# Late expert rows scaled before they are scattered, and the expert order changed, in a mixture-of-experts step

## What was changed

The one-hot matrices are built before the first multiply, with their positions and weights kept in the tile of the sigmoids, and the only count of onehots_done now comes behind them. Ranks 3 and 4, no longer 2 and 4, get the 1 added to their order key. The held rows are multiplied by gate2 on VectorE (late_y, in the buffer of set 2) before the scattering products, the last part straight from PSUM; two more loads bring gate2 in halves. The joined rows are multiplied by gate2 and added to the residual ahead of the scattered rows, whose addition is now the last. The order of join, turn_over and weigh depends on the last expert's number of passes.

```diff
-            pe.wait_ge(S("onehots_done"), 2)
+            pe.wait_ge(S("onehots_done"), 1)
...
-            pe.wait_ge(S("evacuated"), turn(PASSES, LAST))
             for part in range(2):
                 for t in range(NT):
+                    pe.wait_ge(S("held_scaled"), 2 * part + min(t, 1) + 1)
                     for h in range(2):
                         late_part(part, t, h)
-            pe.wait_ge(S("last_held"), 1)
             for t in range(NT):
+                pe.wait_ge(S("last_scaled"), min(t, 1) + 1)
...
             last_pass(PREV - 1, 1)
+            for h in range(2):
+                act.dma_start(g2halves[HALF * h:HALF * h + HALF],
+                              modd[5][:, h * 512:h * 512 + 512].partition_broadcast(HALF)).then_inc(S("g2_in"), 16)
...
-            weigh(0)
-            act.wait_ge(S("written"), 32 * turn(PASSES, PREV))
-            act.wait_ge(S("downed"), turn(PASSES, LAST) + 1)
-            A(ystage[:, 2, :], bank[4][:, :], ACT.Copy).then_inc(S("last_held"), 1)
-            weigh(1)
-            weigh(2)
+                for t in range(NT):
+                    weigh(t)
...
-            for r in (2.0, 4.0):
+            for r in (3.0, 4.0):
                 v(stt(turn_key, rank, r, turn_key, ALU.is_equal, ALU.add))
...
-            marks, held = r1.rearrange(flat), vecT[:, 0:48]
+            marks, held = r1.rearrange(flat), sig.rearrange(flat)
...
+            dve.wait_ge(S("tri_done"), 3)
+            for part in range(3):
+                for t in range(NT):
+                    one, two, n = tri[:, 0:HALF], tri[:, HALF:P], 6 * part + t
+                    d(ts(one, count_row, held[:, 18 + n:19 + n], held[:, n:n + 1], ALU.is_equal, ALU.mult))
+                    v(ts(two, count_row, held[:, 21 + n:22 + n], held[:, n + 3:n + 4], ALU.is_equal, ALU.mult))
+                    one, two = (x.unsqueeze(1).broadcast_to([P, 2, HALF]) for x in (one, two))
+                    v(tt(onehots[part][:, t, :].rearrange("p (h j) -> p h j", h=2), one, two, ALU.add))
             dve.sem_inc(S("onehots_done"), 1)
-            dve.wait_ge(S("tri_done"), 3)
             multiply(0)
             sorted_copy(0)
...
-            matrices(1)
-            matrices(2)
-            matrices(0)
-            dve.sem_inc(S("onehots_done"), 1)
             with dve.Fori(0, NE - 1) as e:
...
+            def scale_prev():
+                dve.wait_ge(S("g2_in"), 48)
+                dve.wait_ge(S("evacuated"), turn(PASSES, PREV) + 1)
+                for g in range(2):
+                    tt(late_y[:, 0, g, :], ystage[:, 0, :], g2halves[:, g, :], ALU.mult).then_inc(S("held_scaled"), 1)
...
             with dve.Else():        # the last expert has at most 64 rows
+                dve.wait_ge(S("g2_in"), 48)
+                join(0)
                 skip_last(1)
                 turn_over(turn(PASSES, LAST))
-
-            join(0)
+                scale_prev()
+
+            dve.wait_ge(S("evacuated"), turn(PASSES, LAST))
+            for g in range(2):
+                tt(late_y[:, 1, g, :], ystage[:, 1, :], g2halves[:, g, :], ALU.mult).then_inc(S("held_scaled"), 1)
             join(1)
-            dve.wait_ge(S("g2_in"), 16)
-            finish(0, 1)
+            dve.wait_ge(S("downed"), turn(PASSES, LAST) + 1)
+            for g in range(2):
+                tt(late_y[:, 2, g, :], bank[4][:, :], g2halves[:, g, :], ALU.mult).then_inc(S("last_scaled"), 1)
             join(2)
-            finish(1, 2)
-            finish(2, 3)
+            for t in range(NT):
+                dve.wait_ge(S("late_added"), t + 1)
+                dve.wait_ge(S("join_step"), 3 * t + 3)
+                x2 = X[:, t, :].rearrange("p (h c) -> p h c", h=2)
+                tt(x2, x2, late_bank(t), ALU.add).then_inc(S("x2_done"), 1)
```

More of the change, by code:

```diff
@@ L175, in build @@
         fnw = view(slot(2), D)
+        g2halves = view(slot(2) + 1024, 2, 512)
+        late_y = view(slot(6), 3, 2, 512)
         late_T = view(slot(2) + 2048, 3, NT, P)
@@ L205, in build @@
         dt1, dt2 = small(2, 2, GP), small(2, 2, GP)
-        scratch = view(cur[0], P)
         pt1, pt2 = small(2, 2, GP), small(2, 2, GP)
@@ L818, in late_part @@
                 half = slice(HALF * h, HALF * h + HALF)
-                return mm(late_bank(t)[:, h, :], late_T[half, part, t, :], ystage[half, part, :],
+                return mm(late_bank(t)[:, h, :], late_T[half, part, t, :], late_y[half, part, min(t, 1), :],
                           start=(part == 0), stop=(part == 2))
-            pe.wait_ge(S("onehots_done"), 2)
+            pe.wait_ge(S("onehots_done"), 1)
             for i in range(3 * NT):
@@ L1191, in _ @@
                     gate_last()
+                    weigh(0)
+                    weigh(1)
                     gate(turn(1, LAST))
@@ L1196, in _ @@
                     skip_last(2)
+                    weigh(2)
             with act.Else():
@@ L1702, in _ @@
                 to_next(e)
+            def scale_prev():
[3 more added lines that the diff above has]
+                    tt(late_y[:, 0, g, :], ystage[:, 0, :], g2halves[:, g, :], ALU.mult).then_inc(S("held_scaled"), 1)
             def join(t):
+                n = 3 * t
                 dve.wait_ge(S("weighed"), t + 1)
@@ L1708, in join @@
                 stt(y0, y1, wts[:, 3 + t:4 + t], y0, ALU.mult, ALU.add).then_inc(S("join_step"), 1)
[L1710 to L1720, removed]
+                dve.wait_ge(S("join_step"), n + 1)
+                tt(y0, y0, g2rows[:, min(t, 1), :], ALU.mult).then_inc(S("join_step"), 1)
+                dve.wait_ge(S("join_step"), n + 2)
+                tt(X[:, t, :], X[:, t, :], y0, ALU.add).then_inc(S("join_step"), 1)
             def skip_last(done):
```

## The program it belongs to

```python
def _moe(h, router_w, router_b, w_gate, w_up, w_down):
    ...
    gates = jnp.sum(jax.nn.one_hot(expert, N_EXPERTS) * w[..., None], axis=1)
    hg = jnp.einsum('td,edf->tef', h, w_gate)          # D_EXPERT = 512
    hu = jnp.einsum('td,edf->tef', h, w_up)
    act = jax.nn.silu(hg) * hu * gates[..., None]
    return jnp.einsum('tef,efd->td', act, w_down)

    x = x + gate2 * moe_out.reshape(x.shape)           # gate2: one row for context, one for latent
    y = _rmsnorm(x, final_norm_w)
```

## Where the time went without the edit

| what | value |
|---|---|
| profiled execution: its own time / its span | 547.45 / 545.7 us |
| PE / DVE / ACT busy, share of the span | 86% / 44% / 27% |
| DMA, mean over the span | 302 GB/s |
| expert passes on TensorE, 21 in all, by place 0 to 15 | 2 1 2 1 1 1 1 3 1 1 2 1 1 1 1 1 |
| start of one pass to the start of the next in one expert (388.92 to 399.74) | 10.82 us |
| the nine one-hot matrices on VectorE (lines 1691 to 1694) | 282.67 to 290.73 us |
| last expert's w_up lands, its second half of gate begins | 507.35, 507.39 us |
| VectorE's last instruction ends | 542.64 us |

### One profiled run, no edit

The page is one execution under the profiler, slowest core; times in us unless marked ns, Lnnn a source line. Parts: engine busy times, 40 slices in busy tenths (PEclk is TensorE's granted clock), DMA queues, the critical chain, the costliest instruction groups (busy, mean ns, idle before and its releaser), DMA issues. The chain is left out here.

```text
span 545.7 us, 8907 instructions
## 1 busy us (share of the span) xinstructions
PE 470.6 (86%) x3241; PEld 230.4 (42%) x3242; DVE 238.7 (44%) x589; ACT 147.9 (27%) x284; POOL 102.3 (19%) x182
## 2 busy tenths in 40 slices
PE   2788989899969999982888999999998999999960
PEld 1125669655559644462352333233333333333320
DVE  2698994999963300766664101111011101111067
ACT  3545794532147610231030010100001100111242
POOL 3000150988870203500500000000000000000400
PEclk9977999999999999985799999999999999999995
DMA  8992046449497999110797999999999999999922
GB/s 286 340 401 98 1 154 216 165 166 343 140 390 290 347 410 415 73 70 1 272 415 284 380 422 386 392 420 417 418 421 419 407 416 420 417 420 421 409 89 115
DMA packets 42475, 164.62 MB, mean 302 GB/s; under 512 B 3242, under 2 KB 4010, under 8 KB 32580
## 3 DMA queue, kind: packets, MB, share of 16 engines
q1 hardware_dynamic: 35440, 144.22, 67.3%
q10 hardware_dynamic: 4580, 11.91, 5.6%
q0 software_dynamic: 2416, 7.98, 3.8%
HBM read 152.76 MB, written 11.34 MB: 301 GB/s over the span
## 5 line engine op out<-in xcount | busy, mean ns | idle before, releaser
L728 PE MATMUL psum<-arena 128*64 128x512 f32 x672 | 149.1, 595 | 14.0 <-PEq L760 11.0
L728 PEld LDWEIGHTS psum<-arena 128*64 128x64 f32 x672 | 49.7, 137 | 99.5 <-issue 95.0
L741 PE MATMUL psum<-arena 128*64 128x512 f32 x336 | 76.1, 593 | 1.9 <-DVE arena L1594 1.6
L1589 DVE TENSOR_TENSOR arena<-arena,psum 128x256 f32<-128x256 f32 x21 | 8.8, 421 | 140.0 <-ACT arena L1056 140.0
L1862 POOL DMA_INDIRECT arena<-sorted_outputs,src_u x6 | 5.7, 951 | 243.8 <-DMA sorted_outputs<-arena 242.3
L741 PEld LDWEIGHTS psum<-arena 128*64 128x64 f32 x336 | 25.9, 137 | 48.0 <-issue 47.5
L656 PE MATMUL psum<-arena 128*128 128x512 f32 x96 | 41.6, 593 | 0.0
L1056 ACT ACTIVATE arena<-psum 128x256 f32<-128x256 f32 x21 | 8.0, 383 | 121.4 <-PE psum L728 121.4
L1076 ACT ACTIVATE arena<-psum 128x512 f32<-128x512 f32 x19 | 11.3, 597 | 59.8 <-PE psum L741 59.8
L656 PEld LDWEIGHTS psum<-arena 128*128 128x128 f32 x96 | 18.1, 190 | 22.1 <-issue 21.8
L1584 DVE COPY arena<-arena 128x512 f32 (+1 forms) x32 | 13.5, 423 | 30.8 <-DVEq L1602 24.8
(11 more groups left out here) (337 smaller groups left out, 645.8 us busy)
## 6 DMA issues: line engine op xcount, KB each, us to landing
arena<-in_w_gate SPq DMA_DIRECT2D x32, 1024.0 KB, 13.4
arena<-in_w_up SPq DMA_DIRECT2D x32, 1024.0 KB, 16.3
arena<-in_w_down SPq DMA_DIRECT2D x16, 2048.0 KB, 14.5
arena<-in_w_mod SPq DMA_DIRECT2D x12, 2048.0 KB, 12.5
arena<-in_w_in SPq DMA_DIRECT2D x3, 2048.0 KB, 21.5
sorted_outputs<-arena ACTq DMA_DIRECT2D x38, 128.0 KB, 6.7
arena<-in_w_out SPq DMA_DIRECT2D x2, 2048.0 KB, 17.2
arena<-modulation_rows ACTq DMA_DIRECT2D x4, 1024.0 KB, 10.5
```

The source lines that it names most:

```text
L728: last = mm(bank[0][HALF * t:HALF * t + HALF, :], xs[:, side, k, :], gu[:, :, k, t * 256:t * 256 + 256], start=(k == 0), stop=(k == KD - 1))
L741: last = mm(bank[4][HALF * h:HALF * h + HALF, :], hiddenT[:, s * P + t * HALF:s * P + t * HALF + HALF], dn[:, 2 * t + s, h * 512:h * 512 + ...
```

## Forecast, written ahead of the run

The prediction took TensorE and the weight loads as nearly balanced, so delayed loads are paid for: 10.8 - 1.8 + 4.2, tail -1 to +1, about -0.7 for the joins, gave +12.5 us, 562 us, range 554 to 568.

## Measured

The kernel now needs 2.8% more time.

| | before | after |
|---|---|---|
| median of the runs, us | 549.89 (547.45 to 551.27, 4 runs) | 565.25 (563.47 to 566.6, 4 runs) |
| profiled execution: time / span, us | 547.45 / 545.7 | 564.13 / 562.4 |
| ratio after to before | | 1.0283 (95% interval 1.0232 to 1.0333) |

The change costs 2.8%, or 15.4 us between the medians. The two profiled executions are 16.7 us apart in span.

The account below looks back on a forecast made before the run.

Parts of the forecast that it names:

- The order: Experts' stage: three passes at place 2 issue the load of place 5 10.8 us later, queues run empty, no catching up.
- term of -0.7 us: Joins at the end: their weights arrive relatively earlier, which takes about 0.7 us off the sum.
- The 1.8 us to be given back: Loads after place 5: small idle stretches on the DMA queues vanish later and give back about 1.8 us.
- The start: One-hot matrices ahead of the first multiply: it moves 5.8 us, a VectorE wait of 1.59 goes, net 4.2 us.
- The tail: Last expert: VectorE's queue full from first join to end, join some 12 us later, chain 23.5 us as before; -1 to +1.
- The late down: Last expert's branch: join before turn_over makes the last down wait for gather and join; no separate cost given.
- The route to no slowdown: TensorE sets the pace, later loads catch up, 4.2 us less some 3.7 of shorter tail remain: 550 us; within 1% 0.08.

## Afterwards

### Why the prediction came out as it did

The main cause: the changed order puts the expert of three passes at place 2, and while TensorE works its third pass all three sets of weight buffers are taken or full, so the DMA queues run empty (0 GB/s from 338 to 342 us, where the kernel before moved 427), and the loads behind never make that up: the last expert's w_up releases TensorE at 523.81 us, and with the order put back at 514.42. With the order alone put back the kernel took 555.5 us instead of 565.3; with the order alone changed, on the kernel before, it took 560.0 where that one took 548.8. The second cause is the one-hot matrices ahead of the first multiply: with them put back alone it took 559.7. The tail is no cause: with both put back it took 551.3 us against 550.9 (ratio 1.0016, 0.9981 to 1.0052).

Point by point:

- **The order.** It was said that the load of place 5 would be issued 10.8 us later, by one pass, and find the queues empty, and that from there on the transfers leave no room to catch up. Shown: from the load of place 3 to that of place 5 it is 34.2 us in the three traces with two passes at place 2 and 45.0 us in the four with three, 10.8 us more. The time went up by 9.8 us (9.4 by the ratios) with the new tail and by 11.2 us (10.4) with the old one. A part is given back only at the end: the first join starts 11.7 to 13.7 us behind the release by the last w_up in the old order and 10.8 to 11.2 us in the new one, so when the weights come late less of the wait for the gathered rows is left. The forecast had this as its term of -0.7 us; between the kernels before and after it is 0.8 us (11.71 against 10.88). The Trainium skill, DMA: Bandwidth & Descriptors, section Where 436 GB/s comes from, puts the ceiling of the ports of the 16 engines at 435 GB/s. The traces agree in kind: after the long stretch, in every slice of 6.75 us from 361.5 to 510 us, the rate is 410 to 425 GB/s. For transfers from HBM the same section names a lower limit of about 358 GB/s for each core; this core, with these rates in its weight loads, went above it, and the measurement decides.
- **The 1.8 us to be given back.** This is the step that failed. Small stretches of low traffic were to vanish behind the long one. From the issue for place 5 to the release by the last w_up it is 178.0 us after, against 176.2 before, where 174.4 had been forecast. In the old order it is also 177.7 us (order put back) and 178.8 (order and matrices put back), in the new one also 177.6 (order changed alone), 177.7 (matrices put back) and 178.1 (turn_over first). So about 178 us is the length of that stretch whatever the order; the single trace of before, with 547.45 us the shortest of its kernel's four runs, was at the fast end; and nothing came back. A load behind a load that came late comes late itself: the slice at 354 us has 357 GB/s after, as the one at 341 us had 352 before.
- **The start.** 5.8 us for the first multiply less 1.59 for a wait that goes, net 4.2. The traces show 5.9 and 5.1 against the first gate pass, or 4.8 and 3.9 on the clock of the span; the time of the runs moved by 4.2 us (551.3 to 555.5) or 5.5 us (559.7 to 565.3). The traces of all kernels give it free of where the first pass began: from the first gate pass to the load of place 3 it is 34.3 to 35.3 us in the three with the matrices ahead and 29.4 to 30.1 us in the five with them behind, 4.9 us by the means. Right, and 0.7 us small.
- **The tail.** Forecast as neutral, -1 to +1; measured with the tail alone +0.4 by the medians and +0.9 by the ratio (-1.0 to +2.9 by its interval). The sum was right, the picture of it was not. VectorE's queue was said to be full from the first join to the end, and its chain to be 23.5 us. The 23.5 us of the kernel before already held idle times of 1.57 and 2.99 us. After, the chain is 24.6 us with two waits on TensorE, 0.47 and 1.22 us, and the chain of waits of the kernel after runs through turn_over, the last down and the scattering products. With turn_over moved ahead of the join it is 21.2 us, and the tail 3.5 us shorter (35.1 against 38.6; four traces with join first have 37.4 to 40.8). So the join ahead of turn_over costs about what the rest of the new tail saves, and the two had cancelled.
- **The late down.** The forecast gave it no higher price than the old one. It took 6.41 us instead of 3.77, TensorE had idled for 6.73 us before it, and the granted clock in it was 0.56, between its two levels of 1.2 and 2.4 GHz, against 1.00 before. The Trainium skill, TensorE: Matmul & The Clock Gate, section Wait — 56ns, not 53.3ns?, gives a start-to-start of 426.7 ns for 512 columns at 1.2 GHz and 215.7 ns at 2.4 GHz. By that page 16 records at the low clock would be an estimated 6.8 us, and the trace's 6.41 us, mostly at the low clock, agrees.
- **The route to no slowdown.** It needed TensorE to set the pace and the later loads to catch up. From 302 to 495 us TensorE does run without a wait for weights, but behind it the loads never catch up: an issue of w_gate at 484.37 us takes 6.39 us, where one at 358.16 took 0.33 us, and from 495 us TensorE waits 11.8 us for w_up.

The sum was 12.5 us; measured were 15.4 by the medians (12.8 to 18.3 by the interval of the ratio). For the order the forecast had 8.3 us (10.8 less 1.8 and 0.7), and the runs have 9.4 to 11.2: the term of 1.8 us that gave nothing back is the largest part of the 2.9 us that were missing. The start was 0.7 us longer than forecast, and the tail up to 1 us. The parts can't be shared out more exactly, as the median of the kernel before itself moved by 1 us between groups of runs.

### What to carry to other kernels

When TensorE and the weight loads are nearly balanced, find the moment when all buffers are full and see how long the oldest one is still worked: the time by which this exceeds the transfers in flight is idle time on the DMA queues, and no later slack on TensorE brings it back, so a long piece doesn't belong where few transfers are queued. A later start is not absorbed by an idle stretch behind it if the same engine sets the end of that stretch. In the queue of one engine, what another engine waits for (here a copy of 0.42 us) goes ahead of work that itself waits for data.

### What the runs showed of the hardware that was not expected

- A skip over branches in TensorE's program usually cost 0.7 to 1.0 us between two passes, but 4.6 us in one place when the expert at place 2 had one pass, with the DMA engines at 422 GB/s. The cause is open.
- The last down, 16 matmul records in every kernel, took between 3.65 and 6.41 us, and its length goes with the granted clock in it:

| kernel | last down, us | granted clock | idle just before, us |
|---|---|---|---|
| order changed so that place 2 has one pass | 3.65 | 1.00 | 0.27 |
| before | 3.77 | 1.00 | 0.27 |
| order changed alone | 3.90 | 1.00 | 0.27 |
| after, turn_over ahead of the join | 4.98 | 0.72 | 2.58 |
| after, matrices put back | 5.02 | 0.71 | 7.00 |
| after, order and matrices put back | 5.16 | 0.70 | 7.17 |
| after, order put back | 5.81 | 0.62 | 9.50 |
| after | 6.41 | 0.56 | 6.73 |

The clock is low only behind idle time, but how low does not follow from the idle time just before: 2.58 us cost as much as 7.17, and 6.73 us more than 9.50. What else decides is not shown; earlier waits for w_up don't order the rows either (3.26 and 1.60 us in the kernel with 5.02 us, 1.75 in that with 5.81).
- The second gate pass of the stage begins in all eight traces after an idle time of 2.2 us. It took 7.09 us at a granted clock of 1.00 in five of them and 8.8 us at 0.80 in the other three. So the same short gap costs nothing in one execution and 1.7 us in another, which is part of the spread between runs.
